# Second block: one loop over both head sets, scores of two units together, first scores early; half a Fourier transform; sixteen early modulation tiles

## The diff under test

- The sets a and b run in one loop of 32 units; scores are issued for two units at a time, and the first two units' scores ahead of the loop, behind chunk 28 of 32 of the projection (for set c behind chunk 16 of 20). Exponentials and bounds follow that order. The projection's last banks are awaited later. The arena of buffers is laid out anew (score buffers and the first bias table apart from the low parts of h), and the bias tables but the first load behind the last projection chunk. Set c uses other PSUM banks.
- The second step of the Fourier transform makes 257 of 512 columns, in an even and an odd sum; VectorE adds them for columns 0 to 256 and subtracts them, in reverse order, for the others. The attention behind it awaits its PSUM banks one at a time.
- Of the first six modulation groups the last has one tile in place of three, so that sixteen tiles come early; there are seventeen groups in all, six later ones in the first round and five in the second. The mask and scan tables load behind two weight chunks, by a semaphore of their own.

```diff
-MODS = [3 * c for c in range(16)]
+MODS = [*range(0, 18, 3), *range(16, 46, 3), 45]
...
-ROUND_MODS = (len(MODS) - FIRST_MODS) // 2
+ROUND_MODS = (6, 5)
...
-        LOW_AT = dict(n1=24 * T, n2=15 * T, n3=24 * T, n4=32 * S + 64, n5=32 * S + 64)
+        LOW_AT = dict(n1=24 * T, n2=15 * T, n3=24 * T, n4=20608, n5=24 * S + 64)
...
-        (E_QA, E_KA, E_VA, E_QB, E_KB, E_VB, E_G, E_SP, E_T, E_BIAS) = carve(
-            (4, S), (4, S), (4, 4, P), (4, S), (4, S), (4, 4, P), (8, S), (6, S), (2, 2, 4, P), (2, 2 * 896))
+        (E_QA, E_KA, E_VA, E_QB, E_KB, E_VB, E_G, _, BIAS0, E_SP, E_T, BIAS1) = carve(
+            (4, S), (4, S), (4, 4, P), (4, S), (4, S), (4, 4, P), (8, S), (64,), (2 * 896,), (6, S), (2, 2, 4, P), (2 * 896,))
...
-            sp.dma_start(const[:, 0:CONST_N], dram["const"]).then_inc(const_in, 16)
+            tables_at = CONST_AT["masks"][0]
+            sp.dma_start(const[:, 0:tables_at], dram["const"][:, 0:tables_at]).then_inc(const_in, 16)
...
             for u in range(2 * FIRST_MODS):
-                sp.dma_start(ADA_EARLY[:, u, :, :], dram["ada"][u]).then_inc(ada_early[u], 16)
+                n = tiles_of(u // 2) * P
+                sp.dma_start(ADA_EARLY[:, u, :, 0:n], dram["ada"][u][:, :, 0:n]).then_inc(ada_early[u], 16)
...
-            for k in range(4):
+            for k in range(2):
+                load_split(sp, "win0", k, k)
+            sp.dma_start(const[:, tables_at:CONST_N], dram["const"][:, tables_at:]).then_inc(tables_in, 16)
+            for k in range(2, 4):
                 load_split(sp, "win0", k, k)
...
             for c in range(2):
-                bank = open_bank(pe, "fb", c)
-                for t in range(4):
-                    for s in range(2):
-                        ins = nc.tensor.matmul(bank[:, :], M_AB[:, t, c, s * P:(s + 1) * P], M_DFT[:, 4 * s + t, :],
-                                               start=(t == 0 and s == 0), stop=(t == 3 and s == 1))
-                sums_done(ins, "fb", c)
-            await_all_taken(pe, "fb")
-            await_all_taken(pe, "nqk")
-            pe.wait_ge(m_rope, 4)
-            for b in range(8):
-                pe.wait_ge(bank_free[b], BANKS_BEFORE["mS"][b])
+                for x in range(2):
+                    bank = open_bank(pe, "fb", 2 * c + x)
+                    for t in range(4):
+                        ins = nc.tensor.matmul(bank[:, 0:HALF], M_AB[:, t, c, x * P:(x + 1) * P], M_DFT[:, 4 * x + t, :],
+                                               start=(t == 0), stop=(t == 3))
+                    sums_done(ins, "fb", 2 * c + x)
...
-            await_all_taken(pe, "winE")
-            pe.wait_ge(e_low, 2)
...
-                for u in range(n + 3):
-                    if u < n:
-                        scores(u)
-                    if 2 <= u < n + 2:
-                        turn(u - 2)
-                    if u >= 3:
-                        values(u - 3)
-                    if u >= 6 and u % 4 == 2:
-                        norms((u - 6) // 4)
...
+                for s in range(EARLY_UNITS, n + 3, 2):
+                    if s < n:
+                        scores(*units[s])
+                        scores(*units[s + 1])
+                    for v in (s - 2, s - 1):
+                        if v < n:
+                            turn(*units[v])
+                        if 1 <= v <= n:
+                            values(*units[v - 1])
+                    if s >= 6 and s % 4 == 2:
+                        kind, u = units[s - 3]
+                        norms(kind, u // 4)
...
+                if c == 28:
+                    pe.wait_ge(e_low, 2)
+                    for u in range(EARLY_UNITS):
+                        scores("a", u)
...
-            attention("a")
-            attention("b")
+            attention("a", "b")
...
-                bank = await_sums(dve, "fb", c)
-                taken(nc.vector.tensor_copy(YM[:, c, :], bank[:, :]), "fb", c)
+                odd, even = M_TMP[:, 0:HALF], await_sums(dve, "fb", 2 * c)
+                taken(nc.vector.tensor_copy(odd, await_sums(dve, "fb", 2 * c + 1)[:, 0:HALF]), "fb", 2 * c + 1)
+                await_taken(dve, "fb", 2 * c + 1)
+                TT(YM[:, c, 0:HALF], even[:, 0:HALF], odd, ALU.add).then_inc(y_even, 1)
+                taken(TT(YM[:, c, HALF:S], even[:, 1:HALF - 1][:, ::-1], odd[:, 1:HALF - 1][:, ::-1], ALU.subtract), "fb", 2 * c)
...
+                    if s < n and (s % 2 == 0 or units[s][0] == "b"):
                         for x in range(2):
-                            negate_and_bound(u, x)
+                            negate_and_bound(*units[s], x)
+                        if units[s][0] != "b":
+                            for x in range(2):
+                                negate_and_bound(*units[s + 1], x)
```

More of the change, by code:

```diff
@@ L1212, in await_values, with units_of @@
                 eng.wait_ge(e_val, 3 * (PAIRS_BEFORE[kind] + p) + i + 1)
+        EARLY_UNITS = 2
+        def units_of(*kinds):
+            return [(kind, u) for kind in kinds for u in range(4 * PAIRS[kind])]
         def scores_place(kind, u, x):
@@ L1388, in _ @@
                     await_sums(sp, "winE", 1)
-                    tables("a", range(2))
+                    tables("a", range(1))
                     first = 8
@@ L1405, in _ @@
                         load_split(sp, "woutE", k, k)
-                    tables("a", range(2, 4))
+                    await_sums(sp, "winE", 31)
+                    tables("a", range(1, 4))
                     tables("b", range(4))
@@ L1444, in mod_turn @@
                 pe.wait_ge(ada_row, g + 1)
-                for i in range(3):
+                for i in range(tiles_of(g)):
                     ins = nc.tensor.matmul(bank[:, 4 * i:4 * i + 4], ADA_ROW[:, g % 3, i * P:(i + 1) * P],
@@ L1826, in _, with scores @@
             ffn(1, (0,), "n3", "n4")
+            VALUES = dict(a=E_VA, b=E_VB, c=C_V)
+            QUERIES_KEYS = dict(a=("winE", 0, 4), b=("winE", 12, 16), c=("winC", 0, 8))
+            own_keys = lambda kind: 4 if kind == "c" else 1
+            def scores(kind, u):
+                p, i = divmod(u, 4)
+                kts = key_tiles(kind, i)
+                a, b = kts[0] * P, (kts[-1] + 1) * P
+                banks = [open_bank(pe, kind + "S", 2 * u + x)[:, 0:b - a] for x in range(2)]
+                stage, q0, k0 = QUERIES_KEYS[kind]
+                own = own_keys(kind)
+                (qh, ql, _), (kh, kl, _) = score_part(stage, q0 + p), score_part(stage, k0 + p // own)
+                for j, (q, k) in enumerate(((qh, kh), (ql, kh), (qh, kl))):
+                    for x in range(2):
+                        o = 64 * x
+                        ins = nc.tensor.matmul(banks[x], q[o:o + 64, i * P:(i + 1) * P], k[o:o + 64, a:b],
+                                               start=(j == 0), stop=(j == 2))
+                        if j == 2:
+                            sums_done(ins, kind + "S", 2 * u + x)
@@ new lines, in turn @@
+            def turn(kind, u):
+                for x in range(1 if kind == "b" else 2):
+                    if kind == "b":
+                        pe.wait_ge(e_mix, u + 1)
+                    else:
+                        pe.wait_ge(e_p, 2 * (UNITS_BEFORE[kind] + u) + x + 1)
+                    bank = open_bank(pe, kind + "T", turned_sum(kind, u, x))
+                    probs = scores_place(kind, u, x)
+                    for j in range(len(key_tiles(kind, u % 4))):
+                        ins = nc.tensor.transpose(bank[:, j * P:(j + 1) * P], probs[:, j * P:(j + 1) * P], ident)
+                    sums_done(ins, kind + "T", turned_sum(kind, u, x))
@@ new lines, in values @@
+            def values(kind, u):
+                p, i = divmod(u, 4)
+                kts = key_tiles(kind, i)
+                sets = range(1 if kind == "b" else 2)
+                for x in sets:
+                    await_taken(pe, kind + "T", turned_sum(kind, u, x))
+                bank = open_bank(pe, kind + "V", p) if i == 0 else bank_ap(kind + "V", p)
+                for j, t in enumerate(kts):
+                    for x in sets:
+                        half = slice(0, P) if kind == "b" else slice(64 * x, 64 * x + 64)
+                        ins = nc.tensor.matmul(bank[half, i * P:(i + 1) * P], VALUES[kind][:, t, p // own_keys(kind), half],
+                                               turned_place(kind, u, x)[:, j, :],
+                                               start=(j == 0), stop=(j == len(kts) - 1))
+                if i == 3:
+                    sums_done(ins, kind + "V", p)
+                else:
+                    ins.then_inc(e_val, 1)
@@ new lines, in norms @@
+            def norms(kind, p):
+                pp = PAIRS_BEFORE[kind] + p
+                pe.wait_ge(e_inv, pp + 1)
+                bank = open_bank(pe, kind + "L", p)
+                for i in range(4):
+                    for x in range(1 if kind == "b" else 2):
```

(160 more changed lines are left out.)

187 lines of the change are left out of this document (53 added, 134 removed).

## What the kernel has to compute

```python
S, D = 512, 1024
mod_l = (silu(c) @ ada_w[l] + ada_b[l])[:, None, :]        # 6 x 1024 columns; shift, scale, gate, twice
hl = rms_norm(xl, norm_mix_w[l]) * (1 + sc1) + sh1

def fourier_mix(p):                                        # 512 x 256, four groups of 64
    xg = p.reshape(bsz, t_len, 4, 64)
    y = jnp.fft.fft2(xg, axes=(1, 3), norm='ortho').real
    return y.reshape(bsz, t_len, 256)

# second block, first layer
ya = dilated_mixture_attention(heads(qa, 8), heads(ka, 8), heads(va, 8))     # set a
a = softmax(q1 @ k1.T * scale + bias) - lam * softmax(q2 @ k2.T * scale + bias)
yb = rms_norm(a @ vb) * (1.0 - lam_init)                                     # set b
x = x + gate * ((concat([ya, yb]) * silu(g)) @ w_out)
# second block, second layer
y = banded_attention_with_sinks(q, k, v, sink)                               # set c
x = x + gate * ((y * silu(g)) @ c_w_out)
```

## Baseline

| what | value |
|---|---|
| median of three runs | 2382.04 us (2379.7 to 2387.19) |
| profiled execution | 2375.85 us, its span 2373.1 us |
| PE busy | 2266.2 us, 95% of the span |
| DVE busy | 1181.3 us, 50% |
| ACT busy | 855.0 us, 36% |
| POOL busy | 945.0 us, 40% |
| PE on the chain that ended last | 70% |
| issue on that chain | 4% |

### One profiled run, no edit

The page is one execution under the profiler, slowest core; times in us unless marked ns, Lnnn a source line. Parts: engine busy times, 40 slices in busy tenths (PEclk is TensorE's granted clock), DMA queues, the critical chain, the costliest instruction groups (busy, mean ns, idle before and its releaser), DMA issues.

```text
span 2373.1 us, 36980 instructions
## 1 busy us (share of the span) xinstructions
PE 2266.2 (95%) x14093; PEld 1932.3 (81%) x14093; DVE 1181.3 (50%) x1899; ACT 855.0 (36%) x1406; POOL 945.0 (40%) x770
## 2 busy tenths in 40 slices
PE   5999999999999999999999999999999998999988
PEld 3978889888888888898878888788887876788766
DVE  4685672457777753343143365663333116671273
ACT  5434342341111122335315442223443236542452
POOL 2435452333444433334422255555665440244202
PEclk9999999999999999999999999999999999999999
DMA  7231231135555521112100025552223321122111
GB/s 284 77 117 72 98 126 68 56 125 193 186 186 186 189 103 62 62 62 90 59 14 10 27 90 185 179 200 98 98 89 120 98 80 48 56 81 91 65 46 71
DMA packets 64919, 245.92 MB, mean 104 GB/s; under 512 B 7264, under 2 KB 8544, under 8 KB 64032
## 3 DMA queue, kind: packets, MB, share of 16 engines
q1 hardware_dynamic: 64560, 243.46, 29.4%
q0 software_dynamic: 240, 0.79, 0.1%
HBM read 241.33 MB, written 2.10 MB: 103 GB/s over the span
## 4 chain that ended last, share of the span: by engine, by line
PE 70%; issue 4%; DVE 3%; POOL 3%; ACT 3%; POOLq 0%; DVEq 0%; ACTq 0%
PE ps L860 13%; PE ps L861 13%; PE ps L862 13%; PE ps L1630 4%; PE ps L1632 4%; PE ps L1633 4%; POOL w_low L478 3%; PE ps L621 2%; PE ps L1867 2%; PE ps L1880 1%; PE ps L1800 1%; PE ps L897 1%; PE ps L898 1%; PE ps L899 1%; ACT arena L2386 1%
## 5 line engine op out<-in xcount | busy, mean ns | idle before, releaser
L478 POOL TENSOR_TENSOR w_low<-ring,w_high 128x512 fp32r<-128x512 f32 (+2 forms) x534 | 759.9, 1445 | 1122.9 <-ACT w_high L469 1116.5
L469 ACT ACTIVATE w_high<-ring 128x1024 fp32r<-128x1024 f32 (+2 forms) x267 | 274.7, 1031 | 950.1 <-PE ps L862 632.6
L860 PE MATMUL ps<-h_high,w_high 128*128 128x512 f32 x1040 | 412.4, 397 | 15.9 <-POOL h_low L723 7.1
L861 PE MATMUL ps<-h_low,w_high 128*128 128x512 f32 x1040 | 408.0, 392 | 0.0
L862 PE MATMUL ps<-h_high,w_low 128*128 128x512 f32 x1040 | 407.6, 392 | 0.0
L860 PEld LDWEIGHTS ps<-h_high,w_high 128*128 128x128 f32 x1040 | 197.1, 189 | 68.2 <-POOL h_low L723 12.0
L862 PEld LDWEIGHTS ps<-h_high,w_low 128*128 128x128 f32 x1040 | 196.8, 189 | 41.9
L861 PEld LDWEIGHTS ps<-h_low,w_high 128*128 128x128 f32 x1040 | 197.3, 190 | 38.1
L2918 DVE TENSOR_TENSOR hidden<-arena,hidden 128x1536 fp32r<-128x1536 f32 (+1 forms) x42 | 87.2, 2077 | 193.3 <-ACT hidden L2178 193.3
L1630 PE MATMUL ps<-hidden,w_high 128*128 128x512 f32 (+1 forms) x504 | 178.6, 354 | 0.0
L1632 PE MATMUL ps<-hidden,w_high 128*128 128x512 f32 (+1 forms) x504 | 178.5, 354 | 0.0
(11 more groups left out here) (486 smaller groups left out, 4801.6 us busy)
## 6 DMA issues: line engine op xcount, KB each, us to landing
const<-late_w_dram SPq DMA_DIRECT2D x112, 512.0 KB, 5.1
ring<-up_dram SPq DMA_DIRECT2D x88, 512.0 KB, 3.3
ring<-down_dram SPq DMA_DIRECT2D x44, 512.0 KB, 3.2
ring<-winE_dram SPq DMA_DIRECT2D x32, 512.0 KB, 3.5
XB<-ada_dram SPq DMA_DIRECT2D x20, 768.0 KB, 5.4
ring<-win_dram SPq DMA_DIRECT2D x20, 512.0 KB, 3.2
ring<-winC_dram SPq DMA_DIRECT2D x20, 512.0 KB, 3.4
arena<-ada_dram SPq DMA_DIRECT2D x12, 768.0 KB, 20.9
```

Source lines behind the costliest of these rows:

```text
L469: nc.scalar.activation(WH[p][:, 0:L], RAW[p][:, 0:L], ACT.Copy).then_inc(w_hi, 1)
L478: ins = nc.gpsimd.tensor_tensor(WL[p][:, to], RAW[p][:, to], WH[p][:, to].bitcast(F32), ALU.subtract)
L860: nc.tensor.matmul(bank[:, 0:n], wh[:, cols], hi, start=(k == 0), stop=False)
L861: nc.tensor.matmul(bank[:, 0:n], wh[:, cols], lo, start=False, stop=False)
```

## A guess before measuring

TensorE was taken to set the end, its work being 95% of the span. Terms -6.9 - 1 - 7 - 6.5 - 4.7 + 2.5 = -23.6 us gave about 2359 us, 8 times in 10 between 2348 and 2371.

## On the chip

The kernel needs nearly the same time, 0.38% more.

The changed kernel took 2390.32 us (median of 14 runs, 2385.15 to 2397.67), the kernel before 2381.37 us (median of 14 runs, 2375.59 to 2393.29). The ratio is 1.0038, with a 95% interval of 1.0024 to 1.0053: slower by 9 us, where 23 us less had been forecast.

A forecast was written before the change was run, and what follows sets the result against it.

The forecast's parts named there:

- Half of the loops' idle time: Second block, loops of the sets: merged sets and scores of two units together give back half the idle time, -6.5 us.
- Early first scores: Entries to first and third sets: scores issued behind an earlier projection chunk give back nearly all idle time, -7 us.
- The Fourier step: Fourier matmuls with 257 of 512 columns take about half, -6.9 us; scores behind them wait less, -1 us.
- The start: Kernel start: less queued ahead of the last modulation tile, -4.7 us; the seventeenth modulation group costs +2.5 us.
- The way to a slower time: Moved buffers cause waits, and paired scores make TensorE wait for VectorE, 0.6 us over 24 pairs: about 2392 us; slower 0.03.
- The other wait: Relocated bias tables and low parts of h make the projection's first chunks or bias loads wait; no separate size given.

## Review

### Why the prediction was wrong

The main cause of the slower time is that scores issued in pairs brought TensorE new waits in the loops of units, most of them for two copies that stood too late in their engines' programs. With the scores of a pair issued together, the transposes of the pair's two units follow each other closely, and in sets a and c (the sets with a copy on ScalarE and one on VectorE for each unit) both use the same two PSUM banks. ScalarE's copy out of the first bank stood in its program behind the exponentials of the scores just issued, and VectorE's copy behind four bounds (the step that adds the bias and takes the maximum). TensorE waited 1.0 to 1.25 us in nearly every pair of set c, and for ScalarE's copies 25.4 us in the whole run, against 10.2 before. With the scores issued one unit at a time and all else as changed the kernel took 2374.35 us in place of 2390.32; with the pairs kept and the two copies moved ahead of that work it took 2370.71 us. Moving ScalarE's copy alone gave 2378.77 us, since VectorE's was nearly as late.

Set b has a loss of its own, which these copies don't explain. There the pairs make TensorE wait for VectorE, for the mix of the two softmaxes and for the bounds. From the matmuls that spread its first reciprocals to those of its last, set b took 32.8 us before and 36.9 us in the changed kernel, still 36.7 us with the copies moved, and 32.2 us with units one by one. In the four kernels in which set b goes in pairs it took 35.3 to 36.9 us, in the three others 32.2 to 32.8; no run took set b's pairs alone.

That engines work off their instructions in order is what makes this so: in one pair of set c ScalarE's copy had its input at 2265.87 us and started at 2266.95, behind two exponentials. The Trainium skill says the same in "TensorE: Matmul & The Clock Gate", section "Architectural detail: the array is 16× 32×32, not 1× 128×128": ScalarE and VectorE are "strict FIFO"; the trace agrees.

Point by point:

- **Half of the loops' idle time, 6.5 us, was to come back from merging and pairing.** This step failed. Set c's loop lost instead: 82 us with 16.3 us idle, against 76 with 6.1. The prediction read the idle time as latency that more work issued ahead would cover; it didn't follow the two PSUM banks of the transposes to the instructions that empty them, and to what stands ahead of those on their engines. The sets a and b took 111.3 us before and 116.7 as changed, with units one by one 106.2, and with the pairs kept and the copies of a and c moved 111.4. So the merged loop, with the early scores, did give time back, 5.1 us with units one by one (1.8 us of it the work of the early scores, moved into the projection); issuing the scores in pairs took more than that away.
- **Early first scores were to give back nearly all of both entries, 7 us.** This step failed as well. TensorE was busy 17.64 of 21 us and 10.12 of 14, as good as before (17.02 and 10.19). The first scores were early, but ScalarE's chain at the entry stayed, and TensorE waited 3.36 us for it. The timeline of the kernel after, ScalarE and then TensorE (L471 rounds weights, L2403 makes the exponentials, L2412 copies out of PSUM, L1880 transposes):

```profile
1953.65 2.00 ACT L471 ACTIVATE w_high<-ring 128x1024 fp32r<-128x1024 f32 x2
1955.66 1.28 ACT L2403 ACT_TABLE_LOAD   x1
1956.96 0.72 ACT L2403 ACTIVATE arena<-arena 128x512 f32<-128x512 f32 x1
...
1958.38 0.57 ACT L2412 ACTIVATE arena<-ps 128x512 f32<-128x512 f32 x1
...
1959.10 1.07 PE L1880 MATMUL ps<-const,arena 128*128 128x128 f32 x8 [3.36 <-ACT arena L2412]
```

  Two weight roundings, a table load and two exponentials precede the first copy. With the copies first the wait was 0.54 us, and TensorE was busy 20.46 of 21 us at that entry and 12.24 of 14 at the other. With units one by one and the copies as changed it was busy 17.82 and 10.30 us, so this loss doesn't come from the pairs. The table load of 1.28 us is what the Trainium skill states in "ScalarE: Activation LUTs", section "What ACT_TABLE_LOAD costs" (1283 ns); of the drain of 1380 ns that it adds, this place shows none, as the next exponential starts 0.02 us after the load.
- **The Fourier step was to give 7.9 us.** The halved matmuls were sized well, but one wait was overlooked. The prediction kept VectorE off the path as long as the rotations end first; but the second sum was put into a PSUM bank that the third rotation held until VectorE got there, and TensorE waited 2.67 us for it. The sums also ran in part at a lower granted clock (0.93 over the stretch), 8.93 us in place of the 7.12 that they took at 1.00. So the stretch fell by 4.1 us only. With the four sums in another order of banks the stretch was 8.5 us shorter than before; the whole kernel then took 2387.94 us, which its interval doesn't set apart from the 2390.32 of the changed kernel.
- **The start was to give 2.2 us net.** Whether it gains is open. The first modulation half arrived at 14.36 us in place of 16.59, but in five other kernels with the same start at 15.93 to 16.20, which is 0.4 to 0.7 us earlier than before. The first product of the first projection began at 44.66 us before, at 42.38 in the changed kernel and in the five others between 41.10 and 47.95. By the end of the first block's rounds and its first feed-forward part, at a sum that began at 982.54 us before, the changed kernel was at 982.91, and the five others between 979.14 and 983.84. The spread in single profiles is larger than the term. With the second block as before, the start and the Fourier step together gave a ratio of 0.9988, and 1 lies in its interval (0.9971 to 1.0005).
- **The way to a slower time** that the prediction named, a wait in every pair, at 2392 us, came nearest to what happened, and a slower kernel had been given a chance of 0.03. It named 0.6 us per pair and VectorE; in set c it was 1.0 to 1.25 us, for ScalarE's copy first and VectorE's close behind, and in set b it was VectorE. The other wait that it named, for the moved buffers, didn't show: they stayed in the kernel that took 2370.71 us. That 2392 lies near the measured 2390.32 is luck: 24 pairs at 0.6 us are 14.4 us, which doesn't lead from 2382 to 2392, and the measured time also holds the 4.1 us that the Fourier step gave.

### What to carry to other kernels

When work is reordered to fill idle time, follow each buffer that is reused sooner than before (here two PSUM banks) to the instruction that empties it, and read what stands ahead of that instruction on its own in-order engine. An instruction that frees a bank for the bottleneck goes ahead of work that nobody waits for yet; here that was worth 20 us, and without it the whole change came out 9 us slower. And when the profile names one releaser of a wait, look for the next one close behind it: moving ScalarE's copy alone gave only 12 of those 20 us. A set of another form wants its own reading: set b lost 4 us to the pairs in another way.

### What the runs showed of the hardware

The granted clock moved between kernels and within one, in stretches that the change didn't touch. Behind set b TensorE worked all of 8 us, from 2072 to 2080, at a granted clock of 0.57, where the kernel before had 1.00 in the corresponding projection. The stretch from the sums for the norm of set b's output to the statistics of the next layer took 54.25 us there, against 51.05 before. The kernel with units one by one had the same (8.00 busy of 8 us at 0.62 from 2064 to 2072, the stretch 54.2 us) and yet was 16 us faster than the changed one, so this isn't the main cause; it shifts a comparison of single profiles by some 3 us at this place. Of the two levels, 1.2 and 2.4 GHz, stretches of 4 us read between 0.50 and 1.00, never lower. The Trainium skill, "TensorE: Matmul & The Clock Gate", section "What's actually happening", has the same two levels and lets recent activity decide between them; the readings agree with the levels.

What went ahead of the falls is seen in part. From 2056 to 2060 TensorE had been busy only 1.45 of 4 us, and the next 4 us read 0.70. But the next 8 us, in which it was busy throughout, read 1.00, and the fall to 0.57 came behind those, after 32 matmuls of one column each (the sums for set b's norm) from 2070.16 on. The same 32 matmuls stand there in all seven kernels: in five the clock fell during or right behind them, and in two (the kernel before, and the one with both copies moved) it stayed at 1.00. Why it falls in some and not in others is open.
